# Branch products of a gated merge as three fp32r products each, the stage walked by halves of rows

### What is the reference?

```python
def hybrid_mixer(h, ...):
    z = h @ w_in
    ..., ga, gb = jnp.split(z, idx, axis=-1)              # 1024 columns each
    y_a = pool_mixer(u_pool, w_pool, pool_scale) @ w_br_a # (1024x512) @ (512x1024)
    ...
    hm = (jax.nn.sigmoid(o) * hm)
    y_b = hm @ w_br_b                                     # (1024x512) @ (512x1024)
    merged = jax.nn.sigmoid(ga) * y_a + jax.nn.sigmoid(gb) * y_b
    return merged @ w_out
```

### What does the change do?

- The loop runs 16 rounds r = (half, j), halves outermost, and PSUM's two sets of four banks alternate by round. Each gate weight tile is so fetched and split twice (32 fetches of 512 KB in place of 16), and each branch weight tile twice as well.
- Branch products go through `multiply_split` too. Branch weights get a high part (ScalarE, one 128x1024 operation a round) and a low part (VectorE, one a round, written into its own tile); the branch rows of a half get theirs in eight operations of 128x512 on each engine ahead of rounds 0 and 8, the low parts written over the rows themselves.
- The gate weights have two raw places instead of three; the ring of split weights keeps three.

```diff
+    ROUNDS = NH * KT
     with ExitStack() as ctx:
         sc = Scope(nc, ctx, "merge")
         done = sc.sem("done")
-        W = split_weights(sc, 3, P, [16 * (n // 3 + 1) for n in range(2 * KT)], done, [4 * n + 4 for n in range(2 * KT)])
+        W = {"raw": sc.sb("raw", [P, 2, KT, P]), "w": sc.sb("w", [P, 3, 2, KT, P], F32R), "slots": 3, "loaded": [sc.sem(f"w{i}") for i in range(2)],
+             "high": sc.sem("w_high"), "split": sc.sem("w_split"), "used": done, "used_at": [2 * n + 1 for n in range(2 * ROUNDS)],
+             "steps": [16 * (n // 2 + 1) for n in range(2 * ROUNDS)]}
         w, raw = W["w"], W["raw"]
-        wb = sc.sb("wb", [P, 2, 2, 4, P])
-        sg = sc.sb("sg", [P, 4, HALF])
+        wb_at = aligned(nc.sbuf_base)
+        wb_raw = sc.sb("wb_raw", [P, 2, 2, 4, P])
+        wb_low = nc.alloc_sbuf_tensor_at("merge_wb_low", [P, 2, 2, 4, P], F32R, offset=wb_at)
+        wb_high = sc.sb("wb_high", [P, 2, 2, 4, P], F32R)
+        src = (M["yT"], M["hmT"])
+        src_high = sc.sb("src_high", [P, 2, 4, HALF], F32R)
+        src_low = [nc.alloc_sbuf_tensor_at(f"merge_src_low{b}", [P, 4, S], F32R, offset=M[at]) for b, at in enumerate(("y_at", "hm_at"))]
+        sg = sc.sb("sg", [P, 2, HALF])
         part = sc.sb("part", [P, 2, HALF])
-        loaded = [sc.sem(f"wb{i}") for i in range(2)]
+        wb_loaded = [sc.sem(f"wb{i}") for i in range(2)]
+        wb_made, wb_split, src_made, src_split = sc.sem("wb_made"), sc.sem("wb_split"), sc.sem("src_made"), sc.sem("src_split")
         sig, out_sem, chain = sc.sem("sig"), sc.sem("out"), sc.sem("chain")
+
+        def cols_of(r):
+            return slice((r // KT) * HALF, (r // KT + 1) * HALF)
+
         with nc.Block() as block:
             @block.sync
             def _(sp):
-                for n in range(2 * KT):
-                    j, which = n // 2, n % 2
-                    if n >= 3:
-                        sp.wait_ge(W["split"], n - 2)
+                for n in range(2 * ROUNDS):
+                    r, which = n // 2, n % 2
+                    j = r % KT
+                    if n >= 2:
+                        sp.wait_ge(W["split"], n - 1)
                     col = (COL_GA, COL_GB)[which] + j * P
-                    sp.dma_start(raw[:, n % 3, :, :], tiled_rows(w_in[:, col:col + P])).then_inc(W["loaded"][n % 3], 16)
+                    sp.dma_start(raw[:, n % 2, :, :], tiled_rows(w_in[:, col:col + P])).then_inc(W["loaded"][n % 2], 16)
                     if which == 0:
-                        if j >= 2:
-                            sp.wait_ge(done, 8 * (j - 1))
-                        for b, src in enumerate((w_br_a, w_br_b)):
-                            sp.dma_start(wb[:, j % 2, b, :, :], tiled_rows(src[:, j * P:(j + 1) * P])).then_inc(loaded[j % 2], 16)
+                        if r >= 2:
+                            sp.wait_ge(done, 4 * (r - 1))
+                        for b, branch in enumerate((w_br_a, w_br_b)):
+                            sp.dma_start(wb_raw[:, r % 2, b, :, :], tiled_rows(branch[:, j * P:(j + 1) * P])).then_inc(wb_loaded[r % 2], 16)
 
             @block.tensor
             def _(pe):
-
-                for j in range(KT):
+                for r in range(ROUNDS):
+                    base = 4 * (r % 2)
                     for which in range(2):
-                        n = 2 * j + which
+                        n = 2 * r + which
                         pe.wait_ge(W["split"], n + 1)
+                        s = n % 3
+                        if which == 0 and r >= 2:
+                            pe.wait_ge(out_sem, r - 1)
+                        for k in range(KT):
+                            mm = multiply_split(pe, ps[:, base + which, :], (w[:, s, 0, k, :], w[:, s, 1, k, :]), (h[:, 0, k, cols_of(r)], h[:, 1, k, cols_of(r)]),
+                                                k == 0, k == KT - 1)
+                        mm.then_inc(done, 1)
                         if which == 0:
-                            pe.wait_ge(loaded[j % 2], 32 * (j // 2 + 1))
-                        s = n % 3
-                        src = (M["yT"], M["hmT"])[which]
-                        for half in range(NH):
-                            base = 4 * half
-                            cols = slice(half * HALF, (half + 1) * HALF)
-                            if which == 0 and j:
-                                pe.wait_ge(out_sem, 2 * (j - 1) + half + 1)
-                            for k in range(KT):
-                                mm = multiply_split(pe, ps[:, base + which, :], (w[:, s, 0, k, :], w[:, s, 1, k, :]), (h[:, 0, k, cols], h[:, 1, k, cols]),
-                                                    k == 0, k == KT - 1)
-                            mm.then_inc(done, 1)
-                            for k in range(4):
-                                mm = pe.matmul(ps[:, base + 2 + which, :], wb[:, j % 2, which, k, :], src[:, k, cols], start=(k == 0), stop=(k == 3))
-                            mm.then_inc(done, 1)
+                            pe.wait_ge(wb_split, r + 1)
+                        for k in range(4):
+                            if r % KT == 0:
+                                pe.wait_ge(src_split, 8 * (r // KT) + 4 * which + k + 1)
+                            mm = multiply_split(pe, ps[:, base + 2 + which, :], (wb_high[:, r % 2, which, k, :], wb_low[:, r % 2, which, k, :]),
+                                                (src_high[:, which, k, :], src_low[which][:, k, cols_of(r)]), k == 0, k == 3)
+                        mm.then_inc(done, 1)
 
             @block.scalar
             def _(act):
-                for n in range(3):
-                    high_weights(act, W, n)
-                for j in range(KT):
+                def high_branch(r):
+                    act.wait_ge(wb_loaded[r % 2], 32 * (r // 2 + 1))
+                    act.activation(wb_high[:, r % 2, :, :, :], wb_raw[:, r % 2, :, :, :], ACT.Copy).then_inc(wb_made, 1)
+
+                def high_source(r, b):
+                    for k in range(4):
+                        act.activation(src_high[:, b, k, :], src[b][:, k, cols_of(r)], ACT.Copy).then_inc(src_made, 1)
+
+                high_source(0, 0)
+                high_source(0, 1)
+                high_weights(act, W, 0)
+                high_branch(0)
+                high_weights(act, W, 1)
+                high_weights(act, W, 2)
+                for r in range(ROUNDS):
+                    if r == KT:
+                        act.wait_ge(done, 4 * KT)
+                        high_source(r, 0)
+                        high_source(r, 1)
                     for which in range(2):
-                        n = 2 * j + which
-                        for half in range(NH):
-                            act.wait_ge(done, 4 * n + 2 * half + 1)
-                            if j:
-                                act.wait_ge(out_sem, 2 * (j - 1) + half + 1)
-                            act.activation(sg[:, 2 * half + which, :], ps[:, 4 * half + which, :], ACT.Sigmoid).then_inc(sig, 1)
-                        if n + 3 < 2 * KT:
+                        n = 2 * r + which
+                        act.wait_ge(done, 2 * n + 1)
+                        if r:
+                            act.wait_ge(out_sem, r)
+                        act.activation(sg[:, which, :], ps[:, 4 * (r % 2) + which, :], ACT.Sigmoid).then_inc(sig, 1)
+                        if n + 3 < 2 * ROUNDS:
                             high_weights(act, W, n + 3)
+                    if r + 1 < ROUNDS:
+                        high_branch(r + 1)
 
             @block.vector
             def _(dve):
                 link = Chain(dve, chain)
-                for n in range(3):
-                    low_weights(dve, W, n)
-                for j in range(KT):
-                    for half in range(NH):
-                        r = 2 * j + half
-                        for which in range(2):
-                            n = 2 * j + which
-                            dve.wait_ge(sig, 2 * n + half + 1)
-                            dve.wait_ge(done, 4 * n + 2 * half + 2)
-                            link(dve.tensor_tensor(part[:, which, :], ps[:, 4 * half + 2 + which, :], sg[:, 2 * half + which, :], ALU.mult))
-                            if half == 0 and n + 3 < 2 * KT and which == 0:
-                                low_weights(dve, W, n + 3)
-                        dve.tensor_tensor(mT[:, j, half * HALF:(half + 1) * HALF], part[:, 0, :], part[:, 1, :], ALU.add).then_inc(out_sem, 1)
-                        dve.wait_ge(out_sem, r + 1)
-                    if 2 * j + 4 < 2 * KT:
-                        low_weights(dve, W, 2 * j + 4)
+
+                def low_branch(r):
+                    dve.wait_ge(wb_made, r + 1)
+                    low_part(dve, wb_low[:, r % 2, :, :, :], wb_raw[:, r % 2, :, :, :], wb_high[:, r % 2, :, :, :]).then_inc(wb_split, 1)
+
+                def low_source(r, b):
+                    for k in range(4):
```

(31 more changed lines are left out.)

### What did one profiled run look like?

One profiled execution on the slowest core, in us unless ns is written; L12 is line 12 of the kernel. 1 busy time (PEld: TensorE's weight loads), 2 busy tenths in 40 slices (PEclk: granted clock), 3 DMA queues, 4 the chain that ended last, 5 costly groups with the idle time before them and its releaser, 6 DMA issues. The chain is left out here.

```text
span 2999.6 us, 36896 instructions
## 1 busy us (share of the span) xinstructions
PE 2634.3 (88%) x12888; PEld 2094.7 (70%) x12888; DVE 1479.4 (49%) x2708; ACT 1181.2 (39%) x1692; POOL 463.7 (15%) x373
## 2 busy tenths in 40 slices
PE   4999799998759999999279998889897978899998
PEld 3887666668648888888257886578797865555578
DVE  3542811113469999999431332666422034555523
ACT  5222411102337777877341441222413134344531
POOL 0000000000004323433010541141210000022220
PEclk8999899998969999999689999899898988999999
DMA  3110021103359999998452772656621221000131
GB/s 96 36 49 22 5 67 42 43 15 119 115 192 389 379 378 379 373 388 339 182 145 91 192 222 66 167 132 155 132 92 36 78 59 29 8 12 15 40 103 60
DMA packets 263102, 408.14 MB, mean 136 GB/s; under 512 B 86107, under 2 KB 179931, under 8 KB 262844
## 3 DMA queue, kind: packets, MB, share of 16 engines
q1 hardware_dynamic: 230768, 334.45, 33.9%
q0 software_dynamic: 20784, 54.62, 5.8%
q10 hardware_dynamic: 11420, 17.32, 2.0%
HBM read 354.85 MB, written 66.46 MB: 140 GB/s over the span
## 5 line engine op out<-in xcount | busy, mean ns | idle before, releaser
L3226 ACT ACTIVATE lattn_pT<-ps 128x512 f32<-128x512 f32 (+1 forms) x160 | 92.0, 576 | 185.5 <-PE ps L3169 184.5
L157 DVE TENSOR_TENSOR moe_wg_low<-moe_wg_raw,moe_wg_high 128x1024 fp32r<-128x1024 f32 x128 | 148.3, 1220 | 20.1 <-ACT moe_wg_high L1359 20.0
L157 DVE TENSOR_TENSOR moe_wd_low<-moe_wd_raw,moe_wd_high 128x1024 fp32r<-128x1024 f32 x128 | 150.9, 1223 | 8.4 <-ACT moe_wd_high L1359 8.4
L3183 PE MATMUL ps<-lattn_pT,c_v 128*65 128x512 f32 (+3 forms) x384 | 149.7, 485 | 0.0
L157 DVE TENSOR_TENSOR moe_wu_low<-moe_wu_raw,moe_wu_high 128x1024 fp32r<-128x1024 f32 x128 | 148.3, 1221 | 1.4 <-ACT moe_wu_high L1359 1.1
L150 PE MATMUL ps<-ab_h,abp_w 128*128 128x512 f32 x336 | 134.9, 401 | 3.5 <-DVE abp_w L157 3.5
L151 PE MATMUL ps<-ab_h,abp_w 128*128 128x512 f32 x336 | 134.3, 400 | 0.0
L152 PE MATMUL ps<-ab_h,abp_w 128*128 128x512 f32 x336 | 134.2, 399 | 0.0
L2416 PE MATMUL ps<-att_qx,att_kx 65*128 65x256 f32 (+1 forms) x512 | 116.3, 362 | 15.6 <-DVE att_sT L2611 15.6
L1359 ACT ACTIVATE moe_wg_high<-moe_wg_raw 128x1024 fp32r<-128x1024 f32 x128 | 125.0, 1055 | 10.7 <-DMA moe_wg_raw<-in_w_e_gate_dram 10.7
L1359 ACT ACTIVATE moe_wd_high<-moe_wd_raw 128x1024 fp32r<-128x1024 f32 x128 | 128.1, 1053 | 0.0
(11 more groups left out here) (552 smaller groups left out, 7704.9 us busy)
## 6 DMA issues: line engine op xcount, KB each, us to landing
moe_wg_raw<-in_w_e_gate_dram SPq DMA_DIRECT2D x128, 512.0 KB, 6.3
moe_wu_raw<-in_w_e_up_dram SPq DMA_DIRECT2D x128, 512.0 KB, 6.3
moe_wd_raw<-in_w_e_down_dram SPq DMA_DIRECT2D x128, 512.0 KB, 7.0
qk_parts<-abp_high POOLq DMA_DIRECT2D x58, 256.0 KB, 12.3
qk_parts<-abp_full POOLq DMA_DIRECT2D x58, 256.0 KB, 12.1
abp_raw<-in_ab_w_in_dram SPq DMA_DIRECT2D x22, 512.0 KB, 5.4
proj_w_raw<-in_w_in_dram SPq DMA_DIRECT2D x20, 512.0 KB, 4.0
merge_raw<-in_w_in_dram SPq DMA_DIRECT2D x16, 512.0 KB, 6.1
```

The source lines that it names most:

```text
L157: return dve.tensor_tensor(low, x, high.bitcast(F32), ALU.subtract)
L3183: mm = pe.matmul(ps[0:C_V + 1, acc + half, q0 + skip - half * HALF:HALF], v, pT[:, g % SUMS, off + skip:off + n], start=(b == 0), stop=(j ...
L3226: act.activation(pT[:, g % SUMS, 0:total], ps[:, 4 + g % 2, 0:total], ACT.Exp, scale=C_SCALE).then_inc(e_done, 1)
```

### How long did it take before?

| what | value |
|---|---|
| median of 3 runs | 3005.37 us (2997.33 to 3008.29) |
| the profiled execution's own time | 3001.33 us |
| its span in the trace | 2999.6 us |
| TensorE busy over the span (page, part 1) | 2634.3 us, 88% |
| VectorE, ScalarE busy | 1479.4 us, 49%; 1181.2 us, 39% |
| first transfer of the merge issued, first matmul, last branch multiply (timeline, tile view) | 372.42, 379.84, 670.8 us |

### Faster or slower?

Faster: a run takes 0.76% less time than it did.

The changed kernel took 2979.92 us (median of 4 runs, 2970.61 to 2982.76). The kernel before, beside it, took 3003.15 us (4 runs). The ratio is 0.9924, 95% interval 0.9901 to 0.9947. The profiled execution after is the fastest of the four: 2970.61 us, span 2968.9 us. So the two profiles differ by more than the medians do.

The account below looks back on a forecast made before the run. The prediction took TensorE's instruction rate to bound the merge stage: branch matmuls fall from about 110 to 89.5 us, everything added is hidden, so about 20 us less gives 2985.5 us, range 2977 to 2995.

Parts of the forecast that it names:

- TensorE bounds the stage: Merge stage: TensorE waits for nobody from its first matmul to its last; only the 10.1 us before the first gate product idle.
- 256 branch records at 0.43 us, 110 us, become 384 at 0.233 us, 89.5 us: Merge branch products on TensorE: splitting each in three removes about 20.5 us from the path that sets the end.
- The added work has room: Merge rounds of 16.8 us: added copies and subtractions leave ScalarE and VectorE under half busy each; doubled fetches 1.5 MB a round.
- The split of the branch weights ends some 3 us into a round and is read after 5.6 us: Each merge round: the split follows the round's last add; its reader comes only after 24 gate matmuls, 5.6 us.
- The strongest rival: Merge rounds: branch split 2.5 us behind the gate product in all 16, 40 us against 20 gained, about 3025 us; slower: 0.05.
- VectorE, busy with the splits of the rows, may end up to 1 us late at the start: Merge start: eight row splits run while first weights are in flight, ScalarE idle 6.96 us, VectorE 7.33; VectorE up to 1 us late.
- fit before the first branch product: Merge round 8: the eight row splits were claimed to fit before that round's first branch product; no separate size given.
- the stage's 20 us: Merge stage: the summed gain forecast for the whole change, about 20 us less, giving 2985.5 us.

### Why was the prediction right, and where a step of it missed?

The main cause of the outcome is the rate of TensorE's instructions in the merge. A plain float32 branch product stood as two matmuls whose weight loads started 0.43 us apart, 0.86 us for a 128x512 product. As three fp32r products it takes 3 x 0.233 = 0.70 us. For 128 products that is about 20.5 us, and the stage, from its first matmul to the first of the next stage, went from 301.89 to 282.04 us. With plain branch products put back into the new order, without the splits that they do not need, the stage took 302.61 us and the kernel 1.0003 times the kernel before (interval 0.9989 to 1.0017): the new order and the doubled fetches of gate and branch weights do not move the time.

- **TensorE bounds the stage.** Right. It waits only before its first matmul, 10.06 us before the change and 9.87 after. With one of the three branch products left out, 128 matmuls of 0.233 us, the stage took 30.1 us less than in the changed kernel, where 128 x 0.233 = 29.8.
- **256 branch records at 0.43 us, 110 us, become 384 at 0.233 us, 89.5 us.** Right: 19.85 us were measured against 20.5. The rows read ahead of the prediction show only a distance of 0.24 us between two gate loads, neither 0.233 nor "0.235 at most"; with 0.24 the sum would have been a gain of 17.9 us. The trace after bears the finer figure out: in one round 24 gate matmuls take 5.61 us, 0.234 us each. Most of the 0.65 us between 19.85 and 20.5 lies in the stage's first matmuls, at the lower of TensorE's two clock levels, 1.2 GHz (granted clock 0.50 there, 1.00 later): their loads start 0.43 us apart, and 11 such steps came first after, 8 before (3 x 0.2 = 0.6 us).
- **The added work has room.** Right. VectorE's busy time in the stage rose from 55 to 98 us and ScalarE's from 41 to 75 us, of 282; the DMA share rose from 0.15 to 0.33.
- **The split of the branch weights ends some 3 us into a round and is read after 5.6 us.** Right: in one round 2.96 and 5.61 us. With that subtraction done twice in every round, 20 us of added work, the stage took 281.21 us, not longer than 282.04. The strongest rival, a split that comes late and costs 40 us, was 2.62 us or more away from happening in every round.
- **VectorE, busy with the splits of the rows, may end up to 1 us late at the start.** It did not. The row splits ended at 377.71 us, the subtraction of the first gate weights began at 378.06, and the first matmul came 0.50 us earlier than before: the first fetch was issued 0.30 us earlier (372.12 against 372.42), and ScalarE, which waited for it, began on the weights 0.50 us earlier (376.97 against 377.47).
- **The step that failed: at round 8, the first of the second half of the rows, the row splits "fit before the first branch product".** Only half of them do. In the timeline after (start, duration, engine, line), with the first branch product of round 8 in the last line but one:

```profile
518.81 2.50 DVE L157 TENSOR_TENSOR merge_src_low<-mix_yT,merge_src_high 128x512 fp32r<-128x512 f32 x4
521.22 2.50 DVE L157 TENSOR_TENSOR merge_src_low<-mix_hmT,merge_src_high 128x512 fp32r<-128x512 f32 x4
521.54 0.39 PE L150 MATMUL ps<-merge_src_high,merge_wb_high 128*128 128x512 f32 x1
521.74 0.60 ACT L926 ACTIVATE merge_sg<-ps 128x512 f32<-128x512 f32 x1 [1.31 <-PE ps L152]
```

The first branch's rows are ready 0.23 us ahead of the product (518.81 + 2.50 = 521.31), the second branch's at 523.72, after it. It cost nothing, because the second branch comes a whole gate product later, and because the order of the splits follows that of the reading. With the branch weights' subtraction done twice, the first branch's row splits too ended after the start of their product at round 8 (522.23 against 521.22 us), and TensorE still did not wait: each of the four was ready when it was read.

On the total, 2985.5 us was forecast and 2979.92 measured, inside the range of 2977 to 2995. How near the total came is in part luck. The forecast took the stage's 20 us from a median of 3005.37, of three runs; in 13 later runs the same kernel had a median of 2998.64 us. The medians of the kernels before and after differ by 23.2 us, but the interval of the ratio, 0.9901 to 0.9947, leaves room for 16 to 30 us. The single profiles differ by 30.7 us, and reading all of it as gain would be a mistake: 8.5 us came in the attention stage, which the change does not touch. That stage took 327 to 337 us in the profiles of five kernels, 335.3 us in the one with two branch products of three and 327.1 us in the changed one, though both have split branches.

The Trainium skill, "FP8 and Floating Point Precision", section "TensorE Precision Notes", says that true FP32 takes four passes through the array, high and low parts of both operands crossed, the low x low product among them. The trace here comes near to that: 0.86 us for a plain product is 3.7 times the 0.233 us of one fp32r product, not four. The passes themselves do not show in it, only two records for each product. The three products of the change leave the low x low one out; what that does to the result's digits is not shown here.

### What carries over to other kernels?

Where TensorE never waits in a stage, price a change of matmul type by the distance between starts of weight loads, not by the mean duration of the records: the durations here fell from 592 to 395 ns, a ratio of 1.5, while the true rate went from 0.43 to 0.233 us, a ratio of 1.85. Three fp32r products in place of one plain float32 product saved about 0.16 us for each 128x512 product here, with the splits on engines that had slack; list for each added operation when it ends and when it is read: here 2.65 us lay between them. A profile pair is one execution of each kernel: take the gain stage by stage, and don't credit a change with what moved in stages it left alone.

### What did the runs show of the hardware that was not expected?

The matmuls at the start of the merge run at the low clock level, after TensorE had stood idle for 10 to 11 us. In the changed kernel the granted clock is 0.50 from 379.30 to 383.00 us and 1.00 from 384.50 us. The weight loads there (start, duration, engine, line; the step from 384.20 to 384.56 us is the last that is longer than 0.24 us):

```profile
379.34 0.29 PEld L150 LDWEIGHTS ps<-mix_h,merge_w 128*128 128x128 f32 x1 [10.27 <-DVE merge_w L157]
379.51 0.33 PEld L151 LDWEIGHTS ps<-mix_h,merge_w 128*128 128x128 f32 x1
379.94 0.33 PEld L152 LDWEIGHTS ps<-mix_h,merge_w 128*128 128x128 f32 x1
...
383.78 0.33 PEld L152 LDWEIGHTS ps<-mix_h,merge_w 128*128 128x128 f32 x1
384.20 0.32 PEld L150 LDWEIGHTS ps<-mix_h,merge_w 128*128 128x128 f32 x1
384.56 0.19 PEld L151 LDWEIGHTS ps<-mix_h,merge_w 128*128 128x128 f32 x1
384.79 0.19 PEld L152 LDWEIGHTS ps<-mix_h,merge_w 128*128 128x128 f32 x1
```

The number of these slow matmuls differs between profiles: 7, 8, 11, 12 and 12 long steps of 0.42 or 0.43 us in one profile of each of the five kernels, though all begin with the same gate products in the same order. That alone moves the stage by up to 1 us (5 x 0.2). In the attention stage the granted clock moved by 0.03 between two profiles of the same 952 matmuls, and the stretch by 8.6 us.
